# Query blocks of a sparse-attention stage in another order, with nine projection matmuls dealt per scoring pair

## The diff under test

The blocks are scored, bisected and attended in the order 0, 1, 2, 3, 5, 7, 6, 4. Where code went by block number for what is really a turn (which of two buffers, which block was two or three turns ago, which of the mask tiles), it goes by place in the order. `PER_PAIR` rises from 8 to 9: while scoring, 144 pairs in all, up to 9 matmuls of fills are dealt per pair in place of 8. The leftover fills now run while VectorE bisects for block 4, and attend 4 comes last. The number of every kind of instruction that does the computation stays as it was. Loads that waited for block 7 or 6 wait for the last or the last but one in the order.

```diff
     def att_steps(self, i):
         return [(kvh, kt) for kvh in range(2) for kt in range(4 * (i + 1))]
 
-    def idx_back(self, i, n, back):
+    def pos(self, i):
+        return self.ORDER.index(i)
+
+    def ago(self, i, k):
+
+        return self.ORDER[self.pos(i) - k] if self.pos(i) >= k else None
+
+    def step_back(self, i, n, back):
 
         n -= back
-        while n < 0 and i > 0:
-            i -= 1
+        while n < 0 and self.pos(i) > 0:
+            i = self.ago(i, 1)
             n += 8 * (i + 1)
         return (i, n) if n >= 0 else None
 
-    def att_back(self, i, n, back):
-        n -= back
-        while n < 0 and i > 0:
-            i -= 1
-            n += 8 * (i + 1)
-        return (i, n) if n >= 0 else None
-
     NFILL = 96
-    PER_PAIR = 8
+    PER_PAIR = 9
+    ORDER = (0, 1, 2, 3, 5, 7, 6, 4)
+    LAST = ORDER[-1]
...
         def score(i):
             order.append(("prod0", i, 0))
-            where[0] = 5 if i else where[0]
+            where[0] = 5 if self.pos(i) else where[0]
             pairs, u, room = 4 * (i + 1), done[0] // 16, 0
             while u < self.NFILL and room + self.fill_cost(u) // 2 <= self.PER_PAIR * pairs:
                 room += self.fill_cost(u)
@@ -952,20 +954,20 @@
                 order.append(("idx", i, n))
                 if p == 1 and c > 0:
                     order.append(("S", i, c - 1))
-                if n == 1 and i >= 3:
-                    order.append(("fin", i - 3, 1))
-                if n == 5 and i >= 3:
-                    order.append(("otr", i - 3, 1))
-                if n == 7 and i >= 3:
-                    order.append(("ot", i - 3, 1))
+                if n == 1 and self.pos(i) >= 3:
+                    order.append(("fin", self.ago(i, 3), 1))
+                if n == 5 and self.pos(i) >= 3:
+                    order.append(("otr", self.ago(i, 3), 1))
+                if n == 7 and self.pos(i) >= 3:
+                    order.append(("ot", self.ago(i, 3), 1))
                 if p % 2 == 1:
                     step()
                 if n == 0 or n % 2 == 1 and n < 2 * pairs - 1:
                     upto = sum(x * pairs <= 16 * room * ((n + 1) // 2 + 1) for x in ends)
                     fill(upto - given)
                     given = upto
-            if i >= 2:
-                order.append(("tab", i, 0))
+            if self.pos(i) >= 2:
+                order.append(("tab", self.pos(i), 0))
             step(("S", i, i))
 
         def attend(i, before=None):
@@ -989,21 +991,20 @@
 
         fill(16)
         step()
-        score(0)
-        score(1)
-        for i in range(NB - 2):
-            score(i + 2)
-            attend(i)
-        attend(NB - 2, NB - 3)
-        order.append(("fin", NB - 2, 1))
+        for i in self.ORDER:
+            score(i)
+            if self.pos(i) >= 2:
+                attend(self.ago(i, 2))
+        attend(self.ORDER[-2], self.ORDER[-3])
+        order.append(("fin", self.ORDER[-2], 1))
         where[0] = 5
         fill(26)
-        step(("otr", NB - 2, 1), ("ot", NB - 2, 1))
+        step(("otr", self.ORDER[-2], 1), ("ot", self.ORDER[-2], 1))
         fill(16 * self.NFILL - done[0])
         step()
         order.append(("tab", NB, 0))
-        attend(NB - 1)
-        order.append(("fin", NB - 1, 1))
+        attend(self.LAST)
+        order.append(("fin", self.LAST, 1))
         return order
...
-        for i in range(2):
+        for i in self.ORDER[:2]:
             self.sp_qb(e, i)
         for kind, i, n in self.dsa_order():
-            if kind == "idx" and i + 2 < NB and n == 8 * (i + 1) - 1:
+            if kind == "idx" and self.pos(i) + 2 < NB and n == 8 * (i + 1) - 1:
                 e.wait_ge(*self.PE.at("masked", i))
-                self.sp_iq(e, i + 2)
-            elif kind == "att" and i + 2 < NB and n == 8 * (i + 1) - 1:
+                self.sp_iq(e, self.ORDER[self.pos(i) + 2])
+            elif kind == "att" and self.pos(i) + 2 < NB and n == 8 * (i + 1) - 1:
                 e.wait_ge(*self.PE.at("sum", i, n))
-                self.sp_qb(e, i + 2)
+                self.sp_qb(e, self.ORDER[self.pos(i) + 2])
             elif kind == "filled":
                 self.sp_fill(e, i)
...
     def act_score(self, e, i, c):
-        if i >= 2:
-            e.wait_ge(*self.DVE.at("negm", i - 2, (4 * (i - 1) + 7) // 8 - 1))
+        two = self.ago(i, 2)
+        if two is not None:
+            e.wait_ge(*self.DVE.at("negm", two, (4 * (two + 1) + 7) // 8 - 1))
         e.wait_ge(*(self.PE.at("masked", i) if c == i else self.PE.at("wsum", i, 8 * c + 7)))
-        e.activation(out=self.Sb[i % 2][:, c * 512:(c + 1) * 512], in_=self.bank(self.banks.of(("score", i, c))), func=AF.Copy).then_inc(self.ACT.mark("S", i, c), 1)
+        e.activation(out=self.Sb[self.pos(i) % 2][:, c * 512:(c + 1) * 512], in_=self.bank(self.banks.of(("score", i, c))), func=AF.Copy).then_inc(self.ACT.mark("S", i, c), 1)
 
     def dve_bis(self, e, i):
-        S, nk = self.Sb[i % 2], 512 * (i + 1)
+        S, nk = self.Sb[self.pos(i) % 2], 512 * (i + 1)
...
         nt = 4 * (i + 1)
-        if i >= 2:
-            e.wait_ge(*self.PE.at("sum", i - 2, 8 * (i - 1) - 1))
-        if i == 4:
+        two, three = self.ago(i, 2), self.ago(i, 3)
+        if two is not None:
+            e.wait_ge(*self.PE.at("sum", two, 8 * (two + 1) - 1))
+        if self.pos(i) == 4:
             e.wait_ge(*self.PE.at("fill", self.fill_at("vm", 7)))
-        if i == 5:
-            e.wait_ge(*self.PE.at("sum", 2, 23))
+        if self.pos(i) == 5:
+            e.wait_ge(*self.PE.at("sum", three, 8 * (three + 1) - 1))
         for c8 in range((nt + 7) // 8):
             ks = slice(c8 * 1024, min(nk, (c8 + 1) * 1024))
-            e.tensor_scalar(out=self.negm[i][:, ks], in0=S[:, ks], scalar1=thr, scalar2=-30000.0, op0=ALU.is_lt, op1=ALU.mult).then_inc(DVE.mark("negm", i, c8), 1)
+            e.tensor_scalar(out=self.negm[self.pos(i)][:, ks], in0=S[:, ks], scalar1=thr, scalar2=-30000.0, op0=ALU.is_lt, op1=ALU.mult).then_inc(DVE.mark("negm", i, c8), 1)
...
     def pe_otr(self, e, i, kvh):
-        b, before = self.banks.take(("otr", i, kvh), (self.ACT, "ot", i, kvh), None if i + kvh == NB else 4 + 2 * kvh)
+        b, before = self.banks.take(("otr", i, kvh), (self.ACT, "ot", i, kvh), None if i == self.LAST and kvh else 4 + 2 * kvh)
...
     def dve_dsa(self, e):
-        for i in range(NB):
+        for i in self.ORDER:
...
-        w["mq", 0] = (1, self.w_in, O_MQ, ("masked", 7))
+        w["mq", 0] = (1, self.w_in, O_MQ, ("masked", self.LAST))
         w["mq", 1] = (0, self.w_in, O_MQ + 512, ("fill", self.NFILL - 1))
-        w["mz", 0] = (2, self.w_in, O_MZ, ("sum", 7, 63))
+        w["mz", 0] = (2, self.w_in, O_MZ, ("sum", self.LAST, 8 * self.LAST + 7))
...
     def sp_mem(self, e):
-        e.wait_ge(*self.PE.at("sum", NB - 2, 8 * (NB - 1) - 1))
+        e.wait_ge(*self.PE.at("sum", self.ORDER[-2], 8 * self.ORDER[-2] + 7))
         e.dma_start(out=self.kmraw, in_=self.km_d.rearrange("u p n -> p u n")).then_inc(self.KV.mark("km"), 16)
-        e.wait_ge(*self.PE.at("sum", NB - 1, 8 * NB - 1))
+        e.wait_ge(*self.PE.at("sum", self.LAST, 8 * self.LAST + 7))
         e.dma_start(out=self.vm, in_=self.vm_d.rearrange("m p n -> p m n")).then_inc(self.KV.mark("all"), 16)
```

More of the change, by code:

```diff
@@ L845, in sp_q @@
                     e.wait_ge(*self.SPILL[v % 4].at(v))
-                self.sp_iq(e, 0)
-                self.sp_iq(e, 1)
+                self.sp_iq(e, self.ORDER[0])
+                self.sp_iq(e, self.ORDER[1])
         for u in range(28, 32):
@@ L1127, in sp_iq @@
                 src = self.iq_d[i, par * 64:(par + 1) * 64, :].rearrange("p (c t) -> p c t", c=8)[:, :, half * 64:(half + 1) * 64]
-                e.dma_start(out=self.iqb[i % 2][half * 64:(half + 1) * 64, par * 8:(par + 1) * 8, :], in_=src).then_inc(self.IQ[i % 2].mark(i), 16)
+                e.dma_start(out=self.iqb[self.pos(i) % 2][half * 64:(half + 1) * 64, par * 8:(par + 1) * 8, :], in_=src).then_inc(self.IQ[self.pos(i) % 2].mark(i), 16)
     def sp_qb(self, e, q):
-        e.dma_start(out=self.qb[q % 2], in_=self.q_d[q].rearrange("p (c t) -> p c t", c=8)).then_inc(self.Q[q % 2].mark(q), 16)
+        e.dma_start(out=self.qb[self.pos(q) % 2], in_=self.q_d[q].rearrange("p (c t) -> p c t", c=8)).then_inc(self.Q[self.pos(q) % 2].mark(q), 16)
     def sp_dsa(self, e):
-        for i in range(2):
+        for i in self.ORDER[:2]:
             self.sp_qb(e, i)
         for kind, i, n in self.dsa_order():
-            if kind == "idx" and i + 2 < NB and n == 8 * (i + 1) - 1:
+            if kind == "idx" and self.pos(i) + 2 < NB and n == 8 * (i + 1) - 1:
                 e.wait_ge(*self.PE.at("masked", i))
-                self.sp_iq(e, i + 2)
-            elif kind == "att" and i + 2 < NB and n == 8 * (i + 1) - 1:
+                self.sp_iq(e, self.ORDER[self.pos(i) + 2])
+            elif kind == "att" and self.pos(i) + 2 < NB and n == 8 * (i + 1) - 1:
```

(34 more changed lines are left out.)

## The program it belongs to

```python
h = rms_norm(x, norm_gain[l]); proj = h @ w_in[l]       # split into a_*, b_*, i_*, m_*, g_*
def block(args):                                        # one block of 128 queries
    rel = relu(einsum('bthd,bsd->bths', iqb, ik) * IDX_DIM ** -0.5)      # 16 heads of 64
    score = einsum('bth,bths->bts', iwb, rel); score = where(causal, score, -inf)
    _, sel = lax.top_k(score, 256)
    ...
    p = softmax(where(valid, q @ k_sel, -inf))          # 8 heads, 2 kv heads of 128
    return p @ v_sel
y_b = (all blocks * silu(b_z)) @ w_branch_b
y_a = (u * spatial_gate(v) * silu(a_z)) @ w_branch_a    # gMLP
y_m = (attention to 256 memory tokens * silu(m_z)) @ w_branch_m
x = x + (sigmoid(g_a) * y_a + sigmoid(g_b) * y_b + sigmoid(g_m) * y_m) @ w_out
```

## The kernel as it stood

| | before |
|---|---|
| time, median of 3 runs | 1755.77 us (1755.13 to 1756.89) |
| the profiled execution | 1760.07 us, span of its slowest core (core 3) 1758.5 us |
| spans of the eight cores | 1743.8 to 1758.5 us |
| TensorE busy in the span | 1663.0 us (95%) |
| VectorE, ScalarE, GpSimd busy | 889.9, 897.7, 390.5 us |
| TensorE busy in 400 to 450, 450 to 500 us | 46.94, 44.18 of 50 us |
| TensorE busy in 900 to 950, 950 to 1000 us | 49.84, 48.34 of 50 us |
| VectorE busy in 400 to 450, 600 to 650, 850 to 900, 950 to 1000 us | 43.53, 38.36, 24.48, 47.06 of 50 us |
| DMA share in 400 to 450, 450 to 500, 500 to 550 us | 0.98, 1.01, 0.20 |

### Profiler output for the unedited kernel

How to read it: one execution, slowest core, us unless ns; L and a number is a source line. 1 busy time by engine, 2 the same in 40 slices (tenths; PEclk the granted TensorE clock), 3 DMA queues, 4 the chain that set the end, 5 groups by cost and what they waited for, 6 DMA issues and landing times.

```text
span 1758.5 us, 30813 instructions; the slowest of 8 cores (1743.8 to 1758.5 us)
## 1 busy us (share of the span) xinstructions
PE 1663.0 (95%) x10080; PEld 842.6 (48%) x10080; DVE 889.9 (51%) x1397; ACT 897.7 (51%) x1538; POOL 390.5 (22%) x526
## 2 busy tenths in 40 slices
PE   2999999899899999999999999999999999999999
PEld 1777744444454444353355464444444444444444
DVE  3788733258898969869589602233412111121121
ACT  3788633577788888787787374745210110101000
POOL 0244474411110112200001000025332221222100
PEclk9999999999999999999999999999999999999999
DMA  9655975679934240324401846336555456484582
GB/s 173 225 194 195 234 102 109 108 89 140 132 50 55 31 54 15 41 37 70 73 11 20 135 106 108 49 52 105 95 84 84 75 81 111 72 156 96 115 191 78
DMA packets 181608, 173.66 MB, mean 99 GB/s; under 512 B 24272, under 2 KB 166864, under 8 KB 176848
## 3 DMA queue, kind: packets, MB, share of 16 engines
q0 software_dynamic: 130416, 94.87, 38.7%
q1 hardware_dynamic: 46144, 67.36, 13.2%
q10 hardware_dynamic: 4896, 9.46, 1.5%
HBM read 248.17 MB, written 18.35 MB: 152 GB/s over the span
## 4 chain that ended last, share of the span: by engine, by line
PE 77%; DVE 9%; DMA 4%; issue 4%; ACT 4%; POOL 1%; DVEq 0%; ACTq 0%; POOLq 0%; SPq 0%
PE ps L375 45%; PE ps L1073 12%; PE ps L1158 4%; DVE junkb L1243 4%; PE ps L1282 3%; PE ps L1266 3%; PE ps L1268 3%; PE ps L1176 2%; DMA wkv<-w_in 2%; DMA wbr<-w_m 1%; DVE xs L608 1%; PE ps L462 1%; ACT relu L1191 1%; DVE bis L1242 1%; DVE bis L1245 1%
## 5 line engine op out<-in xcount | busy, mean ns | idle before, releaser
L1243 DVE TENSOR_SCALAR_CACHE_REDUCE junkb<-S,bis 128x512 uint8<-128x512 f32 (+7 forms) x160 | 417.0, 2606 | 0.2 <-issue 0.2
L375 PE MATMUL ps<-hT,wl 128*128 128x512 bf16 x1536 | 346.4, 380 | 2.8 <-DMA wbr<-w_m 2.8
L1073 PE MATMUL ps<-hT,wf 128*128 128x512 bf16 x1280 | 302.7, 383 | 4.8 <-SPq L364 2.9
L1191 ACT ACTIVATE relu<-ps 128x1024 bf16<-128x1024 f32 x288 | 279.0, 1021 | 53.5 <-PE ps L1158 52.3
L375 PEld LDWEIGHTS ps<-hT,wl 128*128 128x128 bf16 x1536 | 150.5, 98 | 184.9 <-issue 6.3
L1849 ACT ACTIVATE sg<-ps 128x512 f32<-128x512 f32 x64 | 38.2, 597 | 332.1 <-PE ps L375 332.1
L1073 PEld LDWEIGHTS ps<-hT,wf 128*128 128x128 bf16 x1280 | 115.3, 98 | 156.1 <-issue 38.2
L1876 DVE TENSOR_TENSOR sg<-ps,sg 128x512 f32<-128x512 f32 x64 | 44.3, 692 | 283.1 <-PE ps L375 280.1
L1300 ACT ACTIVATE P<-ps 128x512 bf16<-128x512 f32 x288 | 163.2, 602 | 12.1 <-PE ps L1268 1.2
L1158 PE MATMUL ps<-ikT,iqb 64*128 64x512 bf16 x576 | 98.7, 410 | 22.3 <-ACT relu L1191 9.8
L1282 PEld LDWEIGHTS ps<-Vt,P 128*128 128x128 bf16 x1152 | 86.5, 98 | 63.1 <-issue 3.2
(11 more groups left out here) (209 smaller groups left out, 2038.6 us busy)
## 6 DMA issues: line engine op xcount, KB each, us to landing
x<-xall SPq DMA_DIRECT2D x32, 1024.0 KB, 6.2
wl<-w_in POOLq DMA_DIRECT2D x14, 2048.0 KB, 19.7
wf<-w_in POOLq DMA_DIRECT2D x24, 1024.0 KB, 10.1
wq<-w_in POOLq DMA_DIRECT2D x4, 2048.0 KB, 24.5
wf<-w_mkv POOLq DMA_DIRECT2D x8, 1024.0 KB, 12.8
wl<-w_out POOLq DMA_DIRECT2D x4, 2048.0 KB, 19.6
xo<-xown SPq DMA_DIRECT2D x32, 256.0 KB, 7.8
y<-ot ACTq DMA_DIRECT2D x32, 256.0 KB, 4.7
```

Of the source, the lines that this page charges most:

```text
L375: i = e.matmul(self.bank(b)[:, 0:n], lhsT=lhs(k), rhs=rhs(k), start=(k == 0), stop=(k == kc - 1))
L1073: i = e.matmul(b, lhsT=w[:, k, wc:wc + 128], rhs=self.hT[:, k, hs], start=(k == 0), stop=(k == 15))
L1191: e.activation(out=self.relu_of(i, n), in_=self.psum[:, b0:b0 + 2, :], func=AF.Relu).then_inc(self.ACT.mark("relu", i, n), 1)
L1243: e.tensor_scalar(out=self.junkb[:, 0:nk], in0=Sv, scalar1=mid, scalar2=0.5 - TOPK, op0=ALU.is_ge, op1=ALU.add, accum_out=cnt).then_inc(DV ...
```

## On the chip

The kernel needs nearly the same time, 0.42% less.

The changed kernel takes 1750.6 us (median of 8 runs, 1747.6 to 1752.8) against 1757.0 us for the kernel before, run beside it (median of 6 runs, 1755.1 to 1759.9): ratio 0.9958, 95% interval 0.9947 to 0.9968, so about 7 us faster.

What follows compares the result with a forecast made beforehand. TensorE was taken to bound the stage; scoring and leftover terms of 31 us cancel, so 1755.8 - 1.5 (ReLU waits) + 1 (early stretch) = 1755.3 us. Predicted 1755.0 us, between 1748 and 1759.5.

Steps and rivals of the forecast that it cites:

- no change: Whole kernel: time stays about that of the kernel before, as scoring and leftover cancel; given a chance of 0.57.
- the side that had been given 3 chances in 10: Whole kernel: the changed kernel runs faster than the kernel before; given a chance of 0.30.
- ScalarE follows TensorE and not the reverse: Scoring pairs: TensorE takes 2.89 us per pair, and the two ReLUs end before the next pair's products are due.
- these seven waits for a ReLU: Scoring, mostly after a block's first fills: products wait 9.3 us in all; one more fill there saves 1.5 us.
- these two terms cancel: Scoring and leftover: lengthening 144 pairs adds 31 us, and taking 144 matmuls from the leftover saves 31 us.
- the term for the scoring: Scoring: a ninth fill lengthens each of 144 pairs by about 0.217 us, 31 us in all.
- the one for the leftover: Leftover fills after scoring: 144 matmuls fewer, at 0.217 us each, save 31 us.
- The strongest way to the other side: Scoring pairs: if ScalarE's ReLU loop paces most, the ninth matmul is free, some 1745 us; faster overall had 0.30.
- The term for the early stretch: Early part with dense transfers and a 2.9 us spill stall: fills coming sooner cost an allowed 1 us.
- The reordering keeps VectorE off the path: VectorE's bisection: block 4 costs 32 us less than block 7; the old order had about 4 us to spare.
- The last mask: End of VectorE's bisection for block 4: mask ends near 995 us, and attend 4 begins near 1,015.
- No wait for the next weights behind the shorter last attend: Last attend: attend 4, shorter than attend 7 by a third, still covers most of the next weights' load.

## Review

### Why the prediction was right in its range and wrong in its reason

The prediction said 1755.0 us, 1748 to 1759.5, with no change the likeliest. The kernel took 1750.6 us, 0.42% less than the kernel before (ratio 0.9958, 0.9947 to 0.9968): inside the range, on the side that had been given 3 chances in 10. The reason given for "no change" was false, and two errors of opposite sign in part hid each other: 20.1 us won by a mechanism that the sum left out, 11.8 us lost where it had allowed 1. That the time fell inside the range is luck.

**The main cause of the gain: a ninth projection matmul per scoring pair is nearly free, because a pair is paced by the ReLU loop and not by TensorE.** Products, two ReLUs of ScalarE (1.94 us) and the next products, for which the code waits for the second ReLU, form a loop of 2.89 us. With 7 matmuls per pair the pair takes 2.890 us, with 8 also 2.890, with 9 it takes 2.967, with 10 3.181. In such a median pair a matmul costs nothing from 7 to 8, 0.077 us from 8 to 9, and 0.214 us from 9 to 10, about the 0.217 us that one takes in the leftover. The traces show 20.1 us won: 34.7 less in the leftover for 160 matmuls that moved, and 14.6 more in the scoring, 0.09 us for each. (By the median pairs 144 x (0.217 - 0.077) = 20.2 us.) With 7 per pair in the old order the kernel took 1774.8 us (ratio 1.0104): 27.8 us more in the leftover, and only 6.4 less in the scoring.

**The step that failed** is "ScalarE follows TensorE and not the reverse". It was argued from the ReLUs' end at 622.05 us lying before the next products, which started at 622.40:

```profile
622.40 0.67 PE L1158 MATMUL ps<-ikT,iqb 64*128 64x512 bf16 x4
```

That gap of 0.35 us was taken for slack. It is the latency of the loop: it is 0.36 us with 7 matmuls too, although TensorE then visibly idles for 0.27 us ahead of the products. Slack would have grown by the missing 0.217 us. With 9 matmuls, where TensorE does set the pace, it is 0.43. The trace of the kernel before had a test of it too. In seven pairs ScalarE loads a table (1.28 us) ahead of the ReLUs; in one of them they come 1.31 us late and the pair is 1.30 us longer, so nothing of the 0.35 us took it up. The prediction put these seven waits for a ReLU, 9.3 us in all, down to a block's first fills. In the sum, "these two terms cancel" was therefore wrong: the term for the scoring was put at 31 us and measured 14.6, the one for the leftover at 31 and measured 34.7, since whole units of 16 matmuls are dealt and 160 matmuls moved and not 144. The strongest way to the other side, named in one sentence with some 1745 us, was the true mechanism.

The busy share of 95% had spoken for TensorE. With 8 matmuls per pair the matmul rows of most pairs show no idle time at the place where TensorE is held up, as a matmul's shown duration of 0.38 us is longer than the 0.217 us until the next can start. The Trainium skill says as much ("Perfetto Trace Analysis", Identifying the Most-Contended Engine): matmul busy time is a poor measure of distance from the limit, because the matmuls are pipelined. This case's traces agree: at 95% busy, 20 us could be taken out of a stage of 691.

**The term for the early stretch was mis-sized.** The prediction allowed 1 us for spills and loads that come closer together. The attending grew by 11.8 us. In the attending of block 0, 6.1 us longer, ScalarE waits 5.06 us for a buffer that is still being spilled, TensorE stands 5.44 us behind it, and its granted clock is then 0.50 (1.2 GHz) for about 6 us, with matmuls of 0.63 us in place of 0.38. Those of blocks 1 and 3, 2.8 and 2.5 us longer, begin behind a table load for the function of a unit that ends in the last pair, followed by the load for the exponential, each 1.28 us. The Trainium skill ("ScalarE: Activation LUTs", What ACT_TABLE_LOAD costs) gives about 1283 ns for the load itself, which these rows match. With 8 per pair in the first four blocks and 9 after them the attending fell back from 219.3 to 207.3 us and the kernel took 1738.0 us (ratio 0.9896), some 11 us less than the changed one.

**What held.** The reordering keeps VectorE off the path and is needed: with 9 per pair in the old order TensorE waits 28.4 us for the mask of block 7 and the kernel takes 1774.2 us (ratio 1.0101). By itself it gives nothing: the new order with 8 per pair takes 1755.0 us, ratio 0.9997 (0.9986 to 1.0008). The last mask was expected near 995 us, and its last write starts at 997.0. The waits for a ReLU were to shrink by 1.5 us and shrank by 4.6, from 9.8 us to 5.2 over the same stretch, so this term had the right sign and a third of the size. No wait for the next weights behind the shorter last attend appeared.

After the stage the changed kernel is 1.6 us shorter on the mean of its cores (707.1 against 708.7 us). This part takes 707.1 to 709.0 us in the traces of the six kernels, so the difference is no larger than others among them; its cause is not shown.

### What to carry to other kernels

To know whether filler work in a software loop is free, look at the period of the loop and at the lag from the other engine's end to this engine's next dependent start: a lag that is the same wherever you look is a latency in the loop, and slack varies with the amount of filler. Taking one filler away is a cheap test. So is a pair in which the other engine is late for a reason of its own, here a table load: if the period grows by the whole delay, there was no slack. Deal more filler only up to the point where the period grows by the filler's full price, and keep the ends of its units, their spills and their table loads away from the moment where the next stage needs the same engine.

### What was not expected of the hardware

A matmul group's start can hang on a semaphore with no idle time shown: with 8 matmuls ahead of the products about 2.890 - (2.967 - 0.217) = 0.14 us per pair are a wait that the modelled ends of the matmuls cover; with 7 it shows up, as 0.27 us of "issue" and not as a wait for the ReLU. The rows of the weight loads do move with it: ahead of those of the products they are idle for 0.74 us with 7, 0.52 us with 8 and 0.42 us with 9. And a spill of 128 KB to DRAM can hold its buffer long: the eight of the changed kernel, issued between 396.6 and 490.4 us, took 4.1 to 15.2 us to land, median 8.0, and those of the kernel before 1.7 to 14.8 us, median 6.7. The DMA engines' share in 415 to 440 us is 1.29 in the changed kernel and 0.97 in the one before.
